# Ending of a fused layer kernel: three result tiles loaded behind a semaphore, the last expert's sums placed first

## The chip, the cores and the metric

One core of a Trainium2 chip runs the whole program. The metric is device time in microseconds of one execution, on the chip; lower is better. The kernel before has a median of 845.22 us over 3 runs (845.0 to 848.85).

## The reference, cut to what matters

The program is one layer of an encoder on 544 tokens of 1024 numbers (512 prompt tokens and 32 sample tokens), all float32: norm, pooling branch and differential attention, merge, then a mixture of 16 experts in 4 groups with the two best experts for each token, and a last norm. The change lies in the end of the experts and in the last norm:

```
for e in range(N_EXPERTS):
    hid = silu(t @ w_expert_gate[e]) * (t @ w_expert_up[e])
    y = y + combine[:, e:e + 1] * (hid @ w_expert_down[e])
x = x + y
y_prompt = rms_norm(xp, final_norm_g)      # 512 x 1024
y_sample = rms_norm(xs, final_norm_g)      #  32 x 1024
```

rms_norm divides a row by the root of its mean square plus 1e-6 and multiplies by a gain. An expert is used by about 544 * 2 / 16 = 68 tokens, and the kernel gives each one tile of up to 128 rows.

## The kernel before, in words

The kernel is written by hand, engine by engine: each engine has its own instruction list, and the order of the work is the order of these lists. Semaphores alone tie them together. SyncE and GpSimd issue transfers, TensorE multiplies, ScalarE and VectorE do the rest. Every float32 weight chunk (128 x 1024) is split in two parts: ScalarE copies the high part (L980), VectorE subtracts to get the low part (L1623), and TensorE does three products for each (L1748 to L1750).

Sums in memory. The array `acc_rows` (`sum_rows` in the trace) holds x for all 544 tokens. For each expert, GpSimd gathers the rows of its tokens (L592), the engines compute the expert, ScalarE scales the result into `yb` (L1057), and GpSimd adds it to `sum_rows` with a scatter (L605).

The last expert is treated differently. Its tokens' rows of `sum_rows` are gathered into `xg` once the scatter of the expert before has landed (L648 to L652). VectorE adds the expert's result to them in two halves of 512 columns (L1713, "the sums"), ScalarE squares the halves (L1101), and a root (L1107) and a scaling (L1725) give the finished rows of the last expert. These are written straight to the outputs by GpSimd, by row number (L664 for the prompt, L666 for the sample).

The other rows are finished tile by tile. `FINAL = (4, 0, 1, 2, 3)` is the order of the tiles; tile 4 has only the 32 sample rows ("the small tile"). SyncE loads each from `sum_rows` into `fy` (L567 for tile 4, L569 for tiles 0 to 3). ScalarE squares and sums (`final_square`, L1080) and takes the root (`final_root`, L1088), VectorE takes the reciprocal (`final_turn`, L1691) and scales into `ob` (`final_rows`, L1704, "the scaling"). SyncE writes tile 4 and tile 0 out (L573); tiles 1, 2 and 3 go out by GpSimd with a list of the rows that the last expert doesn't own (`late_rows`, L658). GpSimd's list behind the gather is: late rows of tile 1, which wait for the third scaling; a wait for both sends of SyncE and for the last expert's rows (L662, L663); the two writes L664 and L666; late rows of tiles 2 and 3. These five are "the late writes". After them each engine's queue drains and the engines meet (L132 in the trace).

`ROOTS` gives for each tile the number of roots that must be done before its reciprocal, and `LAST_SQUARES` the number of squares that VectorE waits for before it scales the sum of the first half by 1/1024 (L1719).

Before these tiles the last expert itself runs (`item(..., final=True)` on ScalarE, VectorE and TensorE). Its hidden row of 512 numbers is turned in two halves: TensorE transposes (L2204), ScalarE takes the high part (L1044), VectorE the low part (L1638). Each product with the down weights then has two banks of 512 columns; the last expert's third and fourth quarters (`down(2)`, `down(3)`) run for the first bank and then for the second, so that the first sum can start early. `warm(ACT.Sqrt)` (L714) makes ScalarE load the table for the root.

Of the kernel before, what the change touches and what calls it, by code (L numbers as in the profile page):

```python
# [37 lines left out]
ACT = mybir.ActivationFunctionType  # L38
AX = mybir.AxisListType

P = 128
# [5 lines left out]
NT = 5  # L47
# [63 lines left out]
def build(nc, a, o):  # L111
# [20 lines left out]
    with ExitStack() as ctx:  # L132
        sem = lambda n: ctx.enter_context(nc.semaphore(n))
# [172 lines left out]
        EXTRA = (ROWS - EXPERTS) // 2  # L306
        LAST_SQUARES = 3 * NT + 4
        ROOTS = (1, 2, 3, 5, 6)
        eps_added = sem("eps_added")
        fy_in = [sem(f"fy_in{i}") for i in range(NT)]  # L310
        f_out, f_rt, f_done = (sem(n) for n in ("f_out", "f_root", "f_done"))
        ids_done, f_late = sem("ids_done"), sem("f_late")
        acc_in, wgt_done, lw_mm, lw_done = sem("acc_in"), sem("wgt_done"), sem("lw_mm"), sem("lw_done")
# [102 lines left out]
        def _(sp):  # L416
# [150 lines left out]
            sp.dma_start(fy[LAST:P, 4], acc_rows[SEQ:TOK]).then_inc(fy_in[4], 16)  # L567
            for t in range(4):
                sp.dma_start(fy[:, t], acc_rows[P * t:P * (t + 1)]).then_inc(fy_in[t], 16)  # L569
# [11 lines left out]
        def _(pool):  # L581
# [59 lines left out]
            with pool.If(more > 0):  # L641
                with pool.Fori(EXPERTS // 2 - 1, ROWS // 2 - 1) as ip:
# [8 lines left out]
                                    bass.IndirectOffsetOnAxis(ap=idi[:, ROWS - 1:ROWS], axis=0),  # L651
                                    bounds_check=TOK - 1, oob_is_err=False).then_inc(g_in[0], 16)  # L652

            def late_rows(j):
# [18 lines left out]
        def _(act):  # L673
# [35 lines left out]
            def warm(function):  # L709

                warms[0] += 1
                if warms[0] > 1:
                    act.wait_ge(warm_chain, warms[0] - 1)
                nc.scalar.activation(warmed[:], eps[:], function).then_inc(warm_chain, 1)  # L714
# [305 lines left out]
            def item(ip, par, row=None, final=False):  # L1020
# [17 lines left out]
                for half in range(2):  # L1038
                    for c in ((7, 8, 9) if half == 0 else (10, 11)):
                        ahead(c)  # L1040
                    if final and half:
                        warm(ACT.Sqrt)
                    act.wait_ge(hid_mm, 2 * i + half + 1)
                    nc.scalar.activation(hh[:, 2 * half:2 * half + 2, :],  # L1044
                                         ps[:, 4, 256 * half:256 * half + 256].rearrange("p (k n) -> p k n", k=2),
                                         ACT.Copy).then_inc(hid_hi, 1)
                if final:
                    return
                ahead(12)
# [17 lines left out]
            def finish(ip):  # L1067
# [6 lines left out]
                def final_square(j):  # L1074

                    t = FINAL[j]
                    r = every if t < 4 else slice(LAST, P)
                    act.wait_ge(fy_in[t], 16)
                    roots[0] += 1
                    nc.scalar.activation(fsq[r, j % 2, :], fy[r, t, :], ACT.Square, accum_out=rsx[r, t:t + 1]).then_inc(ach, 1)  # L1080
                    squared[j] = roots[0]
# [10 lines left out]
                final_square(1)  # L1092
                act.wait_ge(f_rt, 1)
                final_square(2)
                final_root(1)
                final_root(2)
                for b in range(2):
# [4 lines left out]
                last = roots[0]  # L1102
                act.wait_ge(f_rt, 2)
                final_square(3)
                act.wait_ge(ach, last)
                act.wait_ge(rs15, 1)
                nc.scalar.activation(root15[:], sum15[:, 1:2], ACT.Sqrt, scale=1.0 / D, bias=sum15[:, 0:1]).then_inc(f_rt, 1)  # L1107
                final_root(3)
                final_square(4)
# [14 lines left out]
        def _(dve):  # L1124
# [487 lines left out]
            def item(ip, par, final=False):  # L1612
# [32 lines left out]
                hidden(1)  # L1645
                ahead(10)
                if final:
                    ahead(11)
                    hidden_lo(1)
                    return  # L1650
                hidden_lo(1)
                ahead(11)
# [27 lines left out]
            def finish(ip):  # L1680
# [13 lines left out]
                def final_turn(j):  # L1694

                    t = FINAL[j]
                    turn_root(ROOTS[j], rsx[0 if t < 4 else LAST:P, t:t + 1])

                def final_rows(j):
# [5 lines left out]
                                           op0=ALU.mult, op1=ALU.mult).then_inc(f_done, 1)  # L1705
                dve.wait_ge(gb_in, 48)
                final_turn(0)
                final_rows(0)
                dve.wait_ge(g_in[0], 16 * ip + 32)
                for b in range(2):  # L1710
                    hs = slice(512 * b, 512 * b + 512)
                    dve.wait_ge(m_mm, 24 * ip + 24 + b)
                    V.scalar_tensor_tensor(out=yb[:, 1, hs], in0=ps[:, 5 + b, :], scalar=lw[:, ROWS - 1:ROWS], in1=xg[:, 0, hs],  # L1713
                                           op0=ALU.mult, op1=ALU.add).then_inc(y15_sum, 1)
                final_turn(1)
                final_turn(2)
                final_rows(1)
                dve.wait_ge(ach, LAST_SQUARES)
                V.tensor_scalar(sum15[:, 0:1], sum15[:, 0:1], 1.0 / D, EPS, ALU.mult, ALU.add).then_inc(rs15, 1)  # L1719
                final_rows(2)  # L1720
                turn_root(ROOTS[3] - 1, root15[:])
# [570 lines left out]
```

## Time and profile before

| what | value |
|---|---|
| three runs | 845.0, 845.22, 848.85 us |
| span of the profiled execution | 843.6 us (the profile gives no other time of it) |
| TensorE busy | 821.1 us, 97% |
| VectorE busy | 588.7 us, 70% |
| ScalarE busy | 512.7 us, 61% |
| GpSimd busy | 87.6 us, 10% |
| chain that ended last | TensorE 52%, VectorE 3%, transfers 2%, ScalarE 1% |

The profile is of one execution. The span reaches from its first to its last instruction. Shares of busy time are averages over the whole program: TensorE at 97% tells of the first 828 us; in the last 15 us it does nothing. For a change in the last 40 us the chain of waits and the timelines of that stretch say more than the table. In the timelines, SPq, ACTq and POOLq are the queues of SyncE, ScalarE and GpSimd; PE is TensorE, DVE VectorE, ACT ScalarE, POOL GpSimd.

### The profile page before, as it was taken

To read this page: it belongs to the slowest core of one execution; us is meant where nothing else is said; L and a number is where in the kernel's file an instruction comes from. 1 tells how busy PE (TensorE), PEld (TensorE's weight loads), DVE (VectorE), ACT (ScalarE), POOL (GpSimd) and SP (SyncE) were. 2 spreads that over 40 slices of the span, in tenths; PEclk is the share of its full clock that TensorE was granted. 3 is DMA by queue.
4 is the path that set the end of the run, shared out by engine and by line. 5 is a ranking of instruction groups with operands and counts; after the bars stand their busy time and mean duration, and the time that the engine had idled before them with its cause. 6 is when DMAs were issued, how large, how long until landed. Compare 5 with 4: busy or idle time off the path is not lost.

```text
span 843.6 us, 15839 instructions
## 1 busy us (share of the span) xinstructions
PE 821.1 (97%) x5378; PEld 748.1 (89%) x5378; DVE 588.7 (70%) x957; ACT 512.7 (61%) x935; POOL 87.6 (10%) x76
## 2 busy tenths in 40 slices
PE   8999999999999999999999999999999999999992
PEld 7999999999999999999999888888888888888881
DVE  6373332777677768467467126999989999989995
ACT  7343313666566656565525233488888887888884
POOL 0000000000000000000000001222223322223112
PEclk9999999999999999999999999999999999999996
DMA  9632213232133213332234746699999999999925
GB/s 274 139 103 83 67 44 95 82 109 75 36 104 107 59 54 108 102 101 75 79 123 157 270 177 204 236 371 372 380 377 374 368 368 367 364 368 367 351 70 193
DMA packets 135959, 163.54 MB, mean 194 GB/s; under 512 B 18599, under 2 KB 103719, under 8 KB 135914
## 3 DMA queue, kind: packets, MB, share of 16 engines
q1 hardware_dynamic: 129674, 149.53, 52.7%
q0 software_dynamic: 5952, 12.82, 5.4%
q8 instruction: 28, 0.46, 0.2%
q10 hardware_dynamic: 288, 0.59, 0.2%
q14 instruction: 17, 0.14, 0.1%
HBM read 151.61 MB, written 20.12 MB: 204 GB/s over the span
## 4 chain that ended last, share of the span: by engine, by line
PE 52%; DVE 3%; DMA 2%; issue 1%; ACT 1%; POOLq 0%; POOL 0%; ACTq 0%
PE ps L1748 15%; PE ps L1750 15%; PE ps L1749 15%; PE ps L2182 2%; PE ps L2094 1%; DMA xg<-sum_rows,idi 1%; PE ps L2101 1%; PE ps L2204 1%; DMA sum_rows<-yb,ydn 1%; PE ps L2086 0%; PE ps L2127 0%; PE ps L2128 0%; PE ps L2025 0%; DVE wl L1144 0%; PE ps L1953 0%
## 5 line engine op out<-in xcount | busy, mean ns | idle before, releaser
L1623 DVE TENSOR_TENSOR wl<-rawM,wh 128x1024 fp32r<-128x1024 f32 x189 | 223.9, 1220 | 14.3 <-ACT wh L980 12.4
L980 ACT ACTIVATE wh<-rawM 128x1024 fp32r<-128x1024 f32 x192 | 195.8, 1057 | 6.2 <-PE ps L1750 2.8
L1748 PE MATMUL ps<-hTh,wh 128*128 128x272 f32 (+2 forms) x448 | 131.0, 292 | 1.4 <-ACT qkv L804 1.0
L1750 PE MATMUL ps<-hTh,wl 128*128 128x272 f32 (+2 forms) x448 | 129.5, 289 | 0.0
L1749 PE MATMUL ps<-hTl,wh 128*128 128x272 f32 (+2 forms) x448 | 128.9, 288 | 0.0
L1748 PE MATMUL ps<-wh,xh 128*128 128x256 f32 (+1 forms) x384 | 124.3, 324 | 0.3 <-DVE xl L1669 0.3
L1750 PE MATMUL ps<-wh,xl 128*128 128x256 f32 (+1 forms) x384 | 121.7, 317 | 0.0
L1749 PE MATMUL ps<-wl,xh 128*128 128x256 f32 (+1 forms) x384 | 121.6, 317 | 0.0
L1748 PE MATMUL ps<-wh,hTh 128*128 128x384 f32 x256 | 90.0, 352 | 0.2 <-DVE mA L1254 0.2
L1748 PEld LDWEIGHTS ps<-hTh,wh 128*128 128x128 f32 x448 | 84.3, 188 | 3.0 <-ACT qkv L804 1.3
L1750 PE MATMUL ps<-wh,hTl 128*128 128x384 f32 x256 | 86.3, 337 | 0.0
L1749 PE MATMUL ps<-wl,hTh 128*128 128x384 f32 x256 | 86.0, 336 | 0.0
L1749 PEld LDWEIGHTS ps<-hTl,wh 128*128 128x128 f32 x448 | 84.4, 188 | 0.0
L1750 PEld LDWEIGHTS ps<-hTh,wl 128*128 128x128 f32 x448 | 84.3, 188 | 0.0
L1748 PEld LDWEIGHTS ps<-wh,xh 128*128 128x128 f32 x384 | 72.1, 188 | 9.9 <-issue 3.9
L1144 DVE TENSOR_TENSOR wl<-rawA,wh 128x1024 fp32r<-128x1024 f32 (+2 forms) x41 | 47.7, 1169 | 43.5 <-ACT wh L691 43.3
L1750 PEld LDWEIGHTS ps<-wh,xl 128*128 128x128 f32 x384 | 72.4, 188 | 5.8
L1749 PEld LDWEIGHTS ps<-wl,xh 128*128 128x128 f32 x384 | 72.3, 188 | 5.8
L691 ACT ACTIVATE wh<-rawA 128x1024 fp32r<-128x1024 f32 (+2 forms) x41 | 41.1, 1018 | 45.4 <-PE ps L1750 30.1
L605 POOL DMA_INDIRECT sum_rows<-yb,ydn x15 | 37.7, 2514 | 192.4 <-issue 167.0
L614 POOL DMA_DIRECT2D h_rows<-hb x4 | 2.4, 602 | 519.5 <-DVE hb L1484 519.5
L1748 PE MATMUL ps<-wh,hh 128*128 128x512 f32 x128 | 53.2, 415 | 0.6 <-DVE hl L1638 0.6
(324 smaller groups left out, 1711.5 us busy)
## 6 DMA issues: line engine op xcount, KB each, us to landing
rawM<-in_w_expert_up SPq DMA_DIRECT2D x64, 512.0 KB, 9.2
rawM<-in_w_expert_down SPq DMA_DIRECT2D x64, 512.0 KB, 8.0
rawM<-in_w_expert_gate SPq DMA_DIRECT2D x64, 512.0 KB
rawA<-in_w_in SPq DMA_DIRECT2D x64, 192.0 KB, 3.0
rawA<-in_w_in SPq DMA_DIRECT2D x20, 512.0 KB, 5.3
rawA<-in_w_attn_branch SPq DMA_DIRECT2D x8, 512.0 KB, 3.5
rawA<-in_w_out SPq DMA_DIRECT2D x8, 512.0 KB, 4.2
x<-in_x_prompt SPq DMA_DIRECT2D x4, 512.0 KB, 6.7
```

The costliest lines, as they stand in the source:

```text
L605: pool.indirect_dma_start(acc_rows[:, :], bass.IndirectOffsetOnAxis(ap=ydn[:, par:par + 1], axis=0), yb[:, par, :], None, bounds_check=TOK ...
L691: nc.scalar.activation(split_slot(n)[0][:, 0:w], rawA[:, n % RA, 0:w], ACT.Copy).then_inc(hi_done, 1)
L980: nc.scalar.activation(wh[:, (c + 1) % S, :], rawM[:, slot, :], ACT.Copy).then_inc(m_hi, 1)
L1144: V.tensor_tensor(l[:, 0:w], rawA[:, n % RA, 0:w], h[:, 0:w].bitcast(F32), ALU.subtract).then_inc(lo_done, 1)
L1623: V.tensor_tensor(wl[:, sl, :], rawM[:, slot, :], wh[:, sl, :].bitcast(F32), ALU.subtract).then_inc(m_lo, 1)
L1748: T.matmul(out, sh, mh_, start=start, stop=False, **kw)
L1749: T.matmul(out, sh, ml_, start=False, stop=False, **kw)
L1750: return T.matmul(out, sl, mh_, start=False, stop=stop, **kw)
L2094: ins = T.matmul(ps[:, 6 + m, 20 * i:20 * i + 20], h2T[:, 4 * (s % 2) + k, :], wr[:, 4 * m + k, :], start=k == 0, stop=k == 3)
L2101: T.matmul(ps[:, bank, :], one, many, start=True, stop=True)
L2182: ins = T.transpose(ps[:, 2 + k // 4, P * (k % 4):P * (k % 4 + 1)], xg[:, par, P * k:P * k + P], id_m)
L2204: ins = T.transpose(ps[:, 4, P * k:P * k + P], hid[:, P * k:P * k + P], id_m)
```

## The change

SyncE loads tile 4 and tile 0 as before, then waits for a new semaphore `f_asked` ahead of the loads of tiles 1, 2 and 3. GpSimd raises it with an instruction of its own right behind the gather of the last expert's rows. VectorE does the two sums ahead of the reciprocal and the scaling of tile 4, and moves the reciprocal of tile 1 behind the scaling of tile 0. ScalarE takes the squares of the sums ahead of the square and root of tile 1, and the root of the last expert ahead of the square of tile 2. In the last expert, ScalarE's load of the root's table goes behind the second hidden half, and VectorE takes the second hidden half's low part ahead of the last weight split (c = 11).

```diff
--- before.py
+++ after.py
@@ -304,12 +304,12 @@
         y_out = [sem(f"y_out{i}") for i in range(2)]
         Y0 = (3 * 16, 2 * 16)
         EXTRA = (ROWS - EXPERTS) // 2
-        LAST_SQUARES = 3 * NT + 4
+        LAST_SQUARES = 3 * NT + 3
         ROOTS = (1, 2, 3, 5, 6)
         eps_added = sem("eps_added")
         fy_in = [sem(f"fy_in{i}") for i in range(NT)]
         f_out, f_rt, f_done = (sem(n) for n in ("f_out", "f_root", "f_done"))
-        ids_done, f_late = sem("ids_done"), sem("f_late")
+        ids_done, f_late, f_asked = sem("ids_done"), sem("f_late"), sem("last_gather_asked")
         acc_in, wgt_done, lw_mm, lw_done = sem("acc_in"), sem("wgt_done"), sem("lw_mm"), sem("lw_done")
         y15_sum, rs15, y15_done = sem("last_sum"), sem("last_scale"), sem("last_done")
         g_ch, s_ch = sem("gather_copy"), sem("scatter_copy")
@@ -565,7 +565,9 @@
             sp.wait_ge(m_lo, 24 * pairs - 12)
             sp.wait_ge(y_out[0], 16 * pairs + Y0[0])
             sp.dma_start(fy[LAST:P, 4], acc_rows[SEQ:TOK]).then_inc(fy_in[4], 16)
-            for t in range(4):
+            sp.dma_start(fy[:, 0], acc_rows[0:P]).then_inc(fy_in[0], 16)
+            sp.wait_ge(f_asked, 1)
+            for t in range(1, 4):
                 sp.dma_start(fy[:, t], acc_rows[P * t:P * (t + 1)]).then_inc(fy_in[t], 16)
             for j, t in enumerate(FINAL[:2]):
                 dst, r = (o["y_prompt"][0, t * P:(t + 1) * P], slice(0, P)) if t < 4 else (o["y_sample"][0], slice(LAST, P))
@@ -650,6 +652,7 @@
             pool.indirect_dma_start(xg[:, 0, :], None, acc_rows[:, :],
                                     bass.IndirectOffsetOnAxis(ap=idi[:, ROWS - 1:ROWS], axis=0),
                                     bounds_check=TOK - 1, oob_is_err=False).then_inc(g_in[0], 16)
+            pool.sem_inc(f_asked, 1)
 
             def late_rows(j):
 
@@ -1038,13 +1041,12 @@
                 for half in range(2):
                     for c in ((7, 8, 9) if half == 0 else (10, 11)):
                         ahead(c)
-                    if final and half:
-                        warm(ACT.Sqrt)
                     act.wait_ge(hid_mm, 2 * i + half + 1)
                     nc.scalar.activation(hh[:, 2 * half:2 * half + 2, :],
                                          ps[:, 4, 256 * half:256 * half + 256].rearrange("p (k n) -> p k n", k=2),
                                          ACT.Copy).then_inc(hid_hi, 1)
                 if final:
+                    warm(ACT.Sqrt)
                     return
                 ahead(12)
                 rows_hi(i + 1, 1 - par)
@@ -1090,21 +1092,21 @@
                 final_square(0)
                 final_root(0)
                 final_square(1)
-                act.wait_ge(f_rt, 1)
-                final_square(2)
                 final_root(1)
-                final_root(2)
                 for b in range(2):
                     hs = slice(512 * b, 512 * b + 512)
                     act.wait_ge(y15_sum, b + 1)
                     roots[0] += 1
                     nc.scalar.activation(sq15[:, hs], yb[:, 1, hs], ACT.Square, accum_out=sum15[:, b:b + 1]).then_inc(ach, 1)
                 last = roots[0]
-                act.wait_ge(f_rt, 2)
-                final_square(3)
+                act.wait_ge(f_rt, 1)
+                final_square(2)
+                final_root(2)
                 act.wait_ge(ach, last)
                 act.wait_ge(rs15, 1)
                 nc.scalar.activation(root15[:], sum15[:, 1:2], ACT.Sqrt, scale=1.0 / D, bias=sum15[:, 0:1]).then_inc(f_rt, 1)
+                act.wait_ge(f_rt, 2)
+                final_square(3)
                 final_root(3)
                 final_square(4)
                 final_root(4)
@@ -1644,11 +1646,10 @@
                 ahead(9)
                 hidden(1)
                 ahead(10)
+                hidden_lo(1)
                 if final:
                     ahead(11)
-                    hidden_lo(1)
                     return
-                hidden_lo(1)
                 ahead(11)
                 ahead(12)
                 rows(i + 1)
@@ -1703,20 +1704,20 @@
                     dve.wait_ge(dch, turned[ROOTS[j]])
                     V.scalar_tensor_tensor(out=ob[r, t, :], in0=fy[r, t, :], scalar=rsx[r, t:t + 1], in1=gb[r],
                                            op0=ALU.mult, op1=ALU.mult).then_inc(f_done, 1)
-                dve.wait_ge(gb_in, 48)
-                final_turn(0)
-                final_rows(0)
                 dve.wait_ge(g_in[0], 16 * ip + 32)
                 for b in range(2):
                     hs = slice(512 * b, 512 * b + 512)
                     dve.wait_ge(m_mm, 24 * ip + 24 + b)
                     V.scalar_tensor_tensor(out=yb[:, 1, hs], in0=ps[:, 5 + b, :], scalar=lw[:, ROWS - 1:ROWS], in1=xg[:, 0, hs],
                                            op0=ALU.mult, op1=ALU.add).then_inc(y15_sum, 1)
+                dve.wait_ge(gb_in, 48)
+                final_turn(0)
+                final_rows(0)
                 final_turn(1)
-                final_turn(2)
-                final_rows(1)
                 dve.wait_ge(ach, LAST_SQUARES)
                 V.tensor_scalar(sum15[:, 0:1], sum15[:, 0:1], 1.0 / D, EPS, ALU.mult, ALU.add).then_inc(rs15, 1)
+                final_rows(1)
+                final_turn(2)
                 final_rows(2)
                 turn_root(ROOTS[3] - 1, root15[:])
                 final_turn(3)
```

## Rows read from the trace of the kernel before

**Rows 1.** The chain of waits, end of the span: start us, us, what.

```profile
...
811.98 0.51 issue
812.50 0.03 POOLq L648
...
812.72 6.07 DMA sum_rows<-yb,ydn
...
819.67 8.05 DMA xg<-sum_rows,idi
...
827.75 1.41 DVE yb L1713 x2
...
```

**Rows 2.** Timeline of VectorE: start us, us, engine, line, op, out<-in [idle before].

```profile
...
822.51 2.35 DVE L1623 TENSOR_TENSOR wl<-rawM,wh 128x1024 fp32r<-128x1024 f32 x2
...
826.40 1.28 DVE L1704 SCALAR_TENSOR_TENSOR ob<-fy,rsx,gb 32x1024 f32<-32x1024 f32 x1
...
829.07 0.21 DVE L1691 RECIPROCAL rsx<-rsx 128x1 f32<-128x1 f32 x2
829.26 1.29 DVE L1704 SCALAR_TENSOR_TENSOR ob<-fy,rsx,gb 128x1024 f32<-128x1024 f32 x1
830.47 0.15 DVE L1719 TENSOR_SCALAR sum<-sum 128x1 f32<-128x1 f32 x1
830.53 1.28 DVE L1704 SCALAR_TENSOR_TENSOR ob<-fy,rsx,gb 128x1024 f32<-128x1024 f32 x1
...
831.91 1.28 DVE L1725 SCALAR_TENSOR_TENSOR yb<-yb,root,gb 128x1024 f32<-128x1024 f32 x1
...
834.50 1.28 DVE L1704 SCALAR_TENSOR_TENSOR ob<-fy,rsx,gb 128x1024 f32<-128x1024 f32 x1
```

**Rows 3.** Timeline of GpSimd.

```profile
...
819.67 1.59 POOL L650 DMA_INDIRECT xg<-sum_rows,idi  x1 [4.34 <-DMA sum_rows<-yb,ydn]
832.73 1.38 POOL L658 DMA_INDIRECT out_y_prompt<-ob,kept  x1 [11.46 <-DVE ob L1704]
834.41 0.99 POOL L664 DMA_INDIRECT out_y_prompt<-yb,idi  x1 [0.30 <-issue]
...
838.27 0.98 POOL L658 DMA_INDIRECT out_y_prompt<-ob,kept  x1 [0.31 <-issue]
```

**Rows 4.** Single lines (L1059, L663, L132): ns min/median/max, first and last start.

```profile
L1059 ACTq EVENT_SEMAPHORE  x1: 17/17/17, 531.2 to 531.2; - x1
...
L663 POOLq EVENT_SEMAPHORE  x1: 17/17/17, 833.2 to 833.2; - x1
...
L132 POOLq DRAIN  x1: 7035/7035/7035, 836.4 to 836.4; - x1
```

**Rows 5.** Timeline of ScalarE.

```profile
...
531.44 1.28 ACT L714 ACT_TABLE_LOAD   x1
...
822.85 1.28 ACT L714 ACT_TABLE_LOAD   x1
...
829.83 1.04 ACT L1080 ACTIVATE fsq<-fy 128x1024 f32<-128x1024 f32 x1
...
```

**Rows 6.** Timeline of TensorE.

```profile
...
825.26 0.50 PE L1748 MATMUL ps<-wh,hh 128*128 128x512 f32 x1 [0.58 <-DVE hl L1638]
...
827.93 0.39 PE L1750 MATMUL ps<-wh,hl 128*128 128x512 f32 x1
```

**Rows 7.** Timeline of SyncE.

```profile
...
819.20 1.85 SPq L569 DMA_DIRECT2D fy<-sum_rows  x4
...
```

**Rows 8.** Queues, 821.5-824.5 and 824.5-827.8 (packets, MB, engine share), first gathers, loads of fy.

```profile
q1 hardware_dynamic: 336, 1.24, 101.8%
...
q0 software_dynamic: 144, 0.30, 23.5%
...
xg<-h_rows,idi POOLq DMA_INDIRECT x2, 3.2
...
DMA to landing us min/median/max: 3.5/4.7/6.7
```

## The prediction

> **What bounds the kernel now.** I read the chain of waits first, then the engines' timelines over the last 40 us, then the DMA queues. Up to the last expert the chain is TensorE, which the change does not touch. From 811.7 it leaves TensorE and runs through transfers [rows 1]: the scatter of the second-to-last expert (12.72 to 18.79, times from here on after 800 us), the gather of those sums for the last tile (19.67, 8.05 us, lands 27.72), the two sums of the last expert on VectorE (27.75, 1.41 us). On VectorE's timeline the scalings of tiles 0 and 1 follow (29.26 and 30.53 [rows 2]). GpSimd waits for that third scaling, starts its first late write at 32.73, and five in all follow at one per 1.28 us up to 38.27 + 0.98 = 39.25 [rows 3]; they are issued back to back (34.41 is 0.30 after 32.73 + 1.38). GpSimd's queue then drains until 36.36 + 7.035 = 43.4, and the span ends at 43.6 [rows 4]. So the end is: third scaling + 0.9 + five writes + about 4.4, and what moves the third scaling's end moves the span one for one. The reader is to see in the chain that the small tile's scaling (L1704, 26.40 to 27.68 [rows 2]) is not on it: it fits into the time in which VectorE waits for the gather, and ends 0.04 before it lands.
>
> **The change, part by part.**
>
> *Hold of three loads.* SyncE issues tiles 0 to 3 from 19.20 to 21.05, about 0.46 each [rows 7], so tile 1 goes out at about 19.66. In the changed kernel it waits there for a semaphore that GpSimd raises behind the gather. The question is when. The increment is a queue instruction, and rows show that a queue runs ahead of its engine. ScalarE's increment at L1059 ran at 531.2, while the table load that stands before it in the program began at 531.44 [rows 4, 5]. On GpSimd the queue spent 0.51 us on the scatter (11.98), ran the next line at 12.50, and only then, at 12.72, did the engine begin to write the scatter's descriptors [rows 1]; and its wait at L663 ended at 33.2, within the write that ran from 32.73 to 34.11 [rows 3, 4]. The gather is queued once the scatter has landed (18.79) and its engine part begins at 19.67, 0.88 later, much as for the scatter (11.98 to 12.72, 0.74); so it entered the queue at about 18.93 and the increment comes at 18.93 + 0.51 = 19.44, before the gather's first descriptor. SyncE is busy with tile 0 until 19.63. It finds the semaphore raised, and the hold costs and gains nothing: bounds 0 and, for one more queue instruction and the semaphore's way, +0.1 on three loads that nobody awaits before 29.9. I take 0 for the gather's landing, 27.7.
>
> What the hold could give if it worked: from 21.5 to 24.5 the loads' queue moved 336 packets at 102% of the engines and GpSimd's none, though the gather's descriptors were written by 19.67 + 1.59 = 21.26 [rows 3]; its 144 packets ran only from 24.5 on [rows 8]. The first two gathers, with nothing beside them, landed in 3.2 us [rows 8]. So a gather ahead of three loads lands at 19.67 + 3.2 to 4.5 = 22.9 to 24.2, up to 4.8 us sooner. That is the largest gain in the diff, and rival B takes it.
>
> The Trainium skill (DMA: Bandwidth & Descriptors, section Queues, rings and completion order) says that each DMA engine takes turns between the queues that have work. By that rule the gather would have shared from 21.3 on and landed near 24, hold or not, and holding the loads would be worth nothing even if it worked. The trace disagrees on the landing (27.7, and no packet of GpSimd's in three microseconds). The sum is the same by either, since A has no gain from the hold.
>
> *Hidden half and square-root table.* Today ScalarE loads the table (22.85, 1.28 us) and only then takes the last hidden half, and TensorE waits 0.58 us and starts again at 25.26 [rows 5, 6]. The transposes that it takes are done well before (estimate 23.3: TensorE has six products of 0.233 and their fill between them and its idle time), so in the new order ScalarE takes the half at 23.3 to 23.7. VectorE finishes the first of its two weight splits (22.51, 2.35 for both) near 23.7, does the hidden low half to 24.1, and the last split to 25.3 [rows 2]. TensorE can do the third quarter of bank 0 in between; the other nine products need the last split. It now runs twelve from 25.26 to 27.93 + 0.39 = 28.32 [rows 6], one per 0.233 after the first; nine from 25.33 start their last at 25.33 + 0.34 + 7 x 0.233 = 27.30 and end at 27.7. So 0.6 us sooner. But the first sum starts only when the gather is there, 27.72, and the second follows it in order at 28.41. Both banks are ready, and the 0.6 is hidden: 0. The table load moves to 23.7 to 25.2 and pushes the small tile's square behind it; nobody needs that before 29. Bounds: 0 and -0.66 (when the gather no longer covers it).
>
> *Order on VectorE.* The sums go ahead of the small tile's reciprocal and scaling. The scaling leaves its free place under the gather and enters the chain before the third scaling. Its price: start to start of two scalings with a small operation between is 1.27 (29.26 to 30.53, with the 0.06 of L1719 at 30.47 in it); a reciprocal just ahead of the scaling that uses it costs 0.19 (29.07 to 29.26) [rows 2]. New: sums end 29.16, reciprocal 29.07, scaling of the small tile 29.26, reciprocal 30.47, sum's step 30.53, tile 0 at about 30.66, reciprocal 31.87, tile 1 at 32.06, end 33.34. Today 30.53 + 1.28 = 31.81. That is +1.5 on the third scaling; bounds +1.27 (only the scaling) and +1.6.
>
> *ScalarE.* The squares of the sums come first, then tile 1's. Today they end just before 29.83, where the next square begins (1.04 us) [rows 5]. New: tile 1's square 29.9 to 31.0, its root by 31.35; VectorE wants it at 31.87: slack 0.5. The root of the last expert follows at once, those of tiles 2 and 3 come every 1.4 us (32.9, 34.2) against 33.3 and 36. No cost; if tile 1's load came late this cover is gone (rival C).
>
> *GpSimd.* First late write at 32.73 + 1.5 = 34.25. The second also waits for the last expert's rows (31.91, 1.38 after tile 1's scaling starts [rows 2]; new 32.06 + 1.38 + 1.28 = 34.7) and for the landing of tile 0's send. That send goes out when its scaling ends, 29.26 + 1.28 = 30.54, and the wait behind it ended at 33.2 [rows 4]; it goes out at about 31.95 now, landing by 34.6. A write begins about 0.8 to 1.1 after its queue is free to take it, so 35.9 at the latest, and the engine is busy until 34.25 + 1.38 + 0.30 = 35.93. Just covered. The last tile's scaling ends at 34.50 + 1.28 + 1.5 = 37.3 [rows 2], before its write at 39.8. All five move by 1.5.
>
> **Sum.** 0 (hold) + 0 (hidden half) + 1.5 (scaling on the chain) = +1.5 us on the profiled span, 843.6 to 845.1. The profile gives the span alone and no own time of that execution; the three runs have 845.0, 845.22 and 848.85, so some 1.6 us lie around the span. 845.22 + 1.5 = 846.7.
>
> **Rivals.**
>
> *A, the forecast:* the semaphore is raised before the gather's descriptors exist; gather as now; 846.7. Chance 72%.
>
> *B, the hold works* (the increment waits for the engine, to 21.26 or later, or a shift of tenths is enough to let the gather past). The gather lands by 24.2 and TensorE sets the sums: second sum at 27.75 in place of 28.41, 0.66 sooner. 1.5 - 0.66 = +0.9, 846.1. For it: the gather did stand behind the loads. Against: rows 1 and 4 on queues ahead of their engines. Chance 16%.
>
> *C, slower: the held loads come late.* If the semaphore comes only with the gather's landing at 27.7, tile 1's load goes out at 27.75 and lands 3.5 to 4.7 later [rows 8], 31.3 to 32.4; square and root take 1.5, so VectorE gets the root at 32.8 to 33.9 in place of 31.87: a further 0.9 to 2.0, and tiles 2 and 3 at 0.5 us behind. 847.7 to 849, a little more if the sends collide with it. It decides from the point where tile 1 lands after 30.4. Chance 7%.
>
> *D, not slower:* the gather lands early and TensorE ends early enough that the sums make good the 1.5. The second sum would have to start before 28.41 - 1.5 = 26.9; nine products behind a split that ends at 25.3 put it at 27.7. It needs the last split 0.8 us sooner than the rows allow, or a shorter drain (7.035 now). 844.5 to 845.2. Chance 5%.
>
> **How the numbers follow.** The time is A's. The range holds A with its bounds (+1.27 to +1.6), B and most of C and D, with half a microsecond for the scatter of medians around (845.0 and 845.22 here): 844.7 to 848.5. A change of 0.5%, 4.2 us, is about what a measurement of this kernel can tell. Faster by that (under 841.0) has no mechanism: even the whole 4.8 of the gather is cut by TensorE's end; 2% for what I don't see. Slower by it (over 849.4) needs the upper end of C or something unseen: 4%. The rest, 94%, is within.
>
> **What would show it.** Hold: tile 1's load issued at 19.6 to 19.8 and the gather landing 8 us after its start (A), against 21.3 and 3.5 to 4.5 us (B). Hidden half: TensorE's last product ends near 27.7, its wait before 25.26 is shorter or moved, the table load stands behind the half. Order: the first scaling starts after the sums, the first late write starts 34.2 (A), 33.6 (B). The forecast is wrong if the late writes start before 33.0 or after 34.8, or if the last one is no longer followed by 4.2 us of drain.

## The result, and the profile after

The changed kernel has a median of 849.1 us over 5 runs (846.57 to 849.65), the kernel before 845.42 over 5 (845.0 to 848.85). The ratio is 1.0032, 95% interval 1.0018 to 1.0045 (estimated over all runs; the quotient of the two medians is 1.0044): slower, by 1.5 to 3.8 us, and within the half per cent that was called no measurable change. The forecast was 846.7 with a range up to 848.5. The time moved the way that was forecast and by less than half a per cent; the median of these five runs lies 0.6 us above the range. The profiled execution of the changed kernel was the fastest of the five, 846.57 (span 844.7, against 843.6), and the same program run again (11 runs, below) had a median of 847.6. So what the profile shows of the ending need not hold all of the difference of the medians.

The ending in the profile. First the chain of waits of the changed kernel, start us, us, what:

```profile
811.56 0.51 issue
812.08 0.03 POOLq L650
812.11 0.20 issue
812.30 5.97 DMA sum_rows<-yb,ydn
...
818.41 0.53 issue
818.94 0.02 POOLq L655
818.96 0.20 issue
819.16 7.88 DMA xg<-sum_rows,idi
827.04 0.03 issue
827.06 0.33 DVE yb L1711
...
828.70 1.28 DVE ob L1705
```

L655 is the new increment. GpSimd's queue ran it at 818.94; the gather's engine part began at 819.16. So SyncE had the signal before GpSimd had begun on the gather's descriptors. The gather landed 7.88 us after its start, 8.05 before [rows 1]. And the small tile's scaling (828.70) now stands on the chain.

SyncE's timeline of the changed kernel (start us, us, engine, line, op, tiles):

```profile
818.69 0.43 SPq L568 DMA_DIRECT2D fy<-sum_rows  x1
819.16 1.38 SPq L571 DMA_DIRECT2D fy<-sum_rows  x3
```

Tile 1's load goes out 0.47 us after tile 0's, as before [rows 7]: nothing was held. VectorE's timeline:

```profile
827.06 1.41 DVE L1711 SCALAR_TENSOR_TENSOR yb<-ps,lw,xg 128x512 f32<-128x512 f32 x2 [2.17 <-DMA xg<-sum_rows,idi]
828.50 0.16 DVE L1692 RECIPROCAL rsx<-rsx 32x1 f32<-32x1 f32 x1
828.70 1.28 DVE L1705 SCALAR_TENSOR_TENSOR ob<-fy,rsx,gb 32x1024 f32<-32x1024 f32 x1
830.01 0.16 DVE L1692 RECIPROCAL rsx<-rsx 128x1 f32<-128x1 f32 x1
830.09 0.13 DVE L1718 TENSOR_SCALAR sum<-sum 128x1 f32<-128x1 f32 x1
830.21 1.29 DVE L1705 SCALAR_TENSOR_TENSOR ob<-fy,rsx,gb 128x1024 f32<-128x1024 f32 x1
831.41 0.16 DVE L1692 RECIPROCAL rsx<-rsx 128x1 f32<-128x1 f32 x1
831.61 1.28 DVE L1705 SCALAR_TENSOR_TENSOR ob<-fy,rsx,gb 128x1024 f32<-128x1024 f32 x1
```

VectorE sits idle for 2.17 us until the gather is there; that is the time in which the small tile was scaled before [rows 2]. From the first sum's start to the third scaling's start it takes 831.61 - 827.06 = 4.55 us, in place of 830.53 - 827.75 = 2.78. The late writes follow, GpSimd's timeline:

```profile
833.81 1.37 POOL L661 DMA_INDIRECT out_y_prompt<-ob,kept  x1 [12.95 <-DVE ob L1705]
835.49 0.99 POOL L667 DMA_INDIRECT out_y_prompt<-yb,idi  x1 [0.31 <-issue]
```

They keep their spacing of 1.28 [rows 3], the last starts at 839.35, and the drain takes 7.01 us from 837.4 (7.035 before [rows 4]). The first late write starts 10.89 us before the span ends (10.87 before). TensorE's last product of the changed kernel:

```profile
826.92 0.40 PE L1751 MATMUL ps<-wh,hl 128*128 128x512 f32 x1
```

It ends at 827.32. In this execution everything up to the ending ran 0.42 us early (scatter's start 812.30 against 812.72), so absolute times are not to be compared. From here on I count from the start of the last scatter ("+"): TensorE ended at +15.6 before and ends at +15.0; the first sum started at +15.03 and starts at +14.76; the first late write started at +20.01 and starts at +21.51.

### The profile page after: what moved, and what is told of

Its sections match the earlier page's. It is cut to its first block, busy times and chain, and to the rows that moved or that the text cites. A ratio compares the mean times of both kernels' runs of the same rounds, so it can differ in the third digit from the quotient of the medians.

```text
span 844.7 us, 15840 instructions
## 1 busy us (share of the span) xinstructions
PE 820.3 (97%) x5378; PEld 747.5 (88%) x5378; DVE 588.7 (70%) x957; ACT 512.5 (61%) x935; POOL 87.6 (10%) x76
## 4 chain that ended last, share of the span: by engine, by line
PE 52%; DVE 3%; DMA 2%; issue 1%; ACT 1%; POOLq 0%; POOL 0%; ACTq 0%
PE ps L1749 15%; PE ps L1751 15%; PE ps L1750 15%; PE ps L2183 2%; PE ps L2095 1%; DMA xg<-sum_rows,idi 1%; PE ps L2102 1%; PE ps L2205 1%; DMA sum_rows<-yb,ydn 1%; PE ps L2087 0%; PE ps L2128 0%; DVE ob L1705 0%; PE ps L2129 0%; PE ps L2026 0%; DVE wl L1146 0%
```

## The experiments

Twelve runs, each timed beside the kernel before on the same chip; e1 to e4, e5 to e8, e9 to e11 and e12 ran on four different chips, so across these groups only the ratios are to be compared. The first late write counts most in the traces: from it to the end of the span the kernels before, changed, e1, e2, e3 and e4 have 10.83 to 10.89 us. The last three columns are of one execution each.

| kernel | ratio of times to before, 95% interval | gather, us to landing | first sum | first late write |
|---|---|---|---|---|
| before | | 8.05 | +15.03 | +20.01 |
| changed | 1.0032 (1.0018 to 1.0045) | 7.9 | +14.76 | +21.51 |
| e1 changed, again | 1.0021 (1.0012 to 1.003) | 8.1 | +15.07 | +21.81 |
| e2 order alone | 1.0033 (1.002 to 1.0046) | 8.3 | +15.27 | +22.02 |
| e3 hold alone | 1.0002 (0.9993 to 1.0011) | 8.4 | +15.44 | +20.42 |
| e4 hidden half alone | 1.0007 (0.9998 to 1.0015) | 8.0 | +15.61 | +20.59 |
| e5 before, hold that works | 1.0017 (1.0008 to 1.0026) | 4.6 | +15.01 | +19.99 |
| e6 changed, hold that works | 1.0017 (1.0008 to 1.0026) | 4.4 | +13.73 | +21.14 |
| e7 scaling between the sums | 1.0017 (1.0008 to 1.0026) | 4.6 | +13.75 | +20.37 |
| e8 small tile on GpSimd | 1.0041 (1.0027 to 1.0055) | 4.7 | +13.72 | +22.05 |
| e9 copy, no hold | 0.9995 (0.9986 to 1.0005) | 8.1 | +15.08 | +20.06 |
| e10 before, held by hidden half | 1.0009 (1.0001 to 1.0018) | 7.7 | +14.99 | +19.97 |
| e11 changed, held by hidden half | 1.001 (1.0001 to 1.0019) | 6.8 | +13.74 | +21.12 |
| e12 small tile third | 1.0044 (1.003 to 1.0058) | 8.4 | +15.47 | +21.44 |

**e1, the changed kernel again.**

> The changed kernel once more, unedited. Its five runs had a median 3.7 us above the kernel before, its own profiled run only 1.1 us of span. Theory A (the change costs its scaling on the chain, +1.5 us; the rest is scatter of single executions): the median comes out 1 to 2.5 us above the kernel before, and a profile shows the third scaling about 20.6 us after the start of the scatter before it (19.1 in the kernel before). Rival (the change has a second cost of 1 to 2 us outside the ending, in the loop over experts): median again 3 to 4 us above, and the scatter of the second-to-last expert starts later than 812.7.

Measured: 847.6 (11 runs, 846.92 to 848.56) against 845.72 (29 runs), +1.9 us, interval 1.0 to 2.5. As theory A has it. The third scaling starts 832.40 - 812.80 = 19.60 after the scatter; the expectation gave 20.6 and "19.1 in the kernel before", which were numbers added wrongly (it is 17.8 before; 17.8 + 1.5 is 19.3). The scatter started at 812.80, 0.08 from before: no second cost ahead of the ending in this execution. Executions differ ahead of the ending too: over the profiles here the last scatter starts between 812.24 (e8) and 814.17 (e11).

**e2, the order alone.** On the kernel before, only this and the matching order of ScalarE:

```diff
-                dve.wait_ge(gb_in, 48)
-                final_turn(0)
-                final_rows(0)
                 dve.wait_ge(g_in[0], 16 * ip + 32)
...
+                dve.wait_ge(gb_in, 48)
+                final_turn(0)
+                final_rows(0)
                 final_turn(1)
-                final_turn(2)
-                final_rows(1)
...
+                final_rows(1)
+                final_turn(2)
                 final_rows(2)
```

> Only the new order of sums, squares and roots on VectorE and ScalarE; loads and hidden half as before. Theory A: the whole loss is here, +1.5 us (third scaling starts 1.5 later after the scatter's start; median about 846.9 against 845.4). Rival (the loss comes from the hold or the hidden half): 0.

Measured: 848.68 against 845.72; interval 1.7 to 3.9 us. VectorE's timeline of e2:

```profile
828.27 1.41 DVE L1710 SCALAR_TENSOR_TENSOR yb<-ps,lw,xg 128x512 f32<-128x512 f32 x2 [2.78 <-DMA xg<-sum_rows,idi]
829.90 1.28 DVE L1704 SCALAR_TENSOR_TENSOR ob<-fy,rsx,gb 32x1024 f32<-32x1024 f32 x1
832.81 1.29 DVE L1704 SCALAR_TENSOR_TENSOR ob<-fy,rsx,gb 128x1024 f32<-128x1024 f32 x1
```

First sum to third scaling is 832.81 - 828.27 = 4.54. The whole loss is in this part. Its first late write is 2.0 us later than before, 1.76 by the order and the rest by a gather of 8.3 us; the interval of the time lies above the 1.5 that was expected.

**e3, the hold alone.**

```diff
+            sp.dma_start(fy[:, 0], acc_rows[0:P]).then_inc(fy_in[0], 16)
+            sp.wait_ge(f_asked, 1)
-            for t in range(4):
+            for t in range(1, 4):
...
+            pool.sem_inc(f_asked, 1)
```

> Only the semaphore between the gather and the loads of tiles 1 to 3. Theory A: the increment runs ahead of GpSimd's engine, tile 1's load still goes out 0.46 us after tile 0's, the gather lands 7.9 to 8.1 us after its engine part starts, time 0 +- 0.3 us. Rival B: the gather lands 3.3 to 4.5 us after its start and waits for nothing; time still 0, because VectorE and TensorE are not ready before 827.7, so the trace decides and not the time.

Measured: 845.68 against 845.72, interval -0.6 to +0.9 us. Tile 1's load 0.47 us behind tile 0's (819.06, 819.53), gather 8.4. The hold holds nothing, as A has it.

**e4, the hidden half alone.**

```diff
-                    if final and half:
-                        warm(ACT.Sqrt)
...
                 if final:
+                    warm(ACT.Sqrt)
                     return
...
+                hidden_lo(1)
                 if final:
                     ahead(11)
-                    hidden_lo(1)
                     return
-                hidden_lo(1)
```

> Only the root's table load behind the second hidden half and the low half ahead of the last weight split. Theory A: TensorE ends 0.6 us sooner, the first sum still starts when the gather lands, time 0 +- 0.3 us (the small tile's scaling may start 0.3 us later and push the sums by as much). Rival: it gains the 0.6.

Measured: 845.82 against 845.72, interval -0.2 to +1.3 us. VectorE's timeline of e4:

```profile
826.38 0.16 DVE L1689 RECIPROCAL rsx<-rsx 32x1 f32<-32x1 f32 x1 [1.51 <-ACT rsx L1087]
826.57 1.28 DVE L1702 SCALAR_TENSOR_TENSOR ob<-fy,rsx,gb 32x1024 f32<-32x1024 f32 x1
827.89 1.41 DVE L1711 SCALAR_TENSOR_TENSOR yb<-ps,lw,xg 128x512 f32<-128x512 f32 x2
```

The bracket of the expectation is what the trace shows, with 0.6 us in place of 0.3. The root of the small tile is late, its scaling starts at +14.29 (+13.68 before), and the sums start behind it at +15.61, although the gather had landed (8.0 after 819.10, 827.1). With the small tile ahead of the sums the later table load is a small loss in the trace and no gain; the time can't tell it from nothing.

**e5, a hold that works, on the kernel before.** The increment becomes an instruction of GpSimd's engine, which stands in line behind the gather's descriptors; the rest is e3's edit:

```diff
+            pool.tensor_copy(ydn[:, 0:1], idi[:, 0:1]).then_inc(f_asked, 1)
```

> The kernel before, with a hold that works: the semaphore is raised by a small copy on GpSimd's engine behind the gather, so it can't come before the gather's descriptors are written. Theory (the loads ahead of it are what the gather waits behind): tile 1's load goes out about 2 us after the gather's start, the gather lands 3.3 to 4.5 us after its start in place of 8. Rival (round turns between queues, or the gather is slow by itself): it still lands 6 to 8 us after. In time nothing either way, 0 +- 0.3 us: VectorE's scaling of the small tile ends at about 15.0 us after the scatter's start and TensorE's second bank at 15.6.

GpSimd's and SyncE's timelines of e5:

```profile
819.66 1.46 POOL L652 DMA_INDIRECT xg<-sum_rows,idi  x1 [4.49 <-DMA sum_rows<-yb,ydn]
821.12 1.04 POOL L655 COPY ydn<-idi 128x1 int32<-128x1 int32 x1
832.55 1.38 POOL L661 DMA_INDIRECT out_y_prompt<-ob,kept  x1 [10.39 <-DVE ob L1707]
834.53 1.94 POOL L667 DMA_INDIRECT out_y_prompt<-yb,idi  x1 [0.60 <-issue]
```

```profile
819.18 0.43 SPq L568 DMA_DIRECT2D fy<-sum_rows  x1
822.19 1.27 SPq L571 DMA_DIRECT2D fy<-sum_rows  x3
```

Tile 1's load goes out 2.5 us after the gather's start, and the gather lands in 4.6 us in place of 8.05. In the queue view of 821.5 to 824.5, where GpSimd's queue had moved nothing before [rows 8], it now moves its 144 packets:

```profile
q0 software_dynamic: 144, 0.30, 38.6%
q1 hardware_dynamic: 103, 0.36, 44.4%
```

So the gather did wait behind the loads, and rival B's mechanism is real; the change just does not set it off. The sums start at +15.01 as before, because the small tile's scaling ends there. The time, though, was expected unchanged and is 846.92 against 845.43, interval 0.7 to 2.2 us. The profiled execution (846.58) has it in one place: the second late write takes 1.94 in place of 0.99, behind a gap of 0.60 in place of 0.30, which is 1.2 us on all that follow. Whether this is what the median shows stays open; see e9 and e10.

**e6, the changed kernel with that hold.** The same line in place of `pool.sem_inc(f_asked, 1)`.

> The changed kernel with the same working hold. Rival B of the prediction made real: the second sum starts when TensorE ends, about 15.05 us after the scatter's start, in place of 15.4 to 15.75; the first late write about 21.15 after it, in place of 21.5 to 21.8 (20.0 in the kernel before). Time +1.0 to +1.3 us against the kernel before: still slower, as the small tile's scaling stays on the chain. If instead the hold was the whole point, it would come out at or below the kernel before.

VectorE's timeline of e6:

```profile
826.13 0.75 DVE L1711 SCALAR_TENSOR_TENSOR yb<-ps,lw,xg 128x512 f32<-128x512 f32 x1 [1.14 <-PE ps L1751]
827.45 0.75 DVE L1711 SCALAR_TENSOR_TENSOR yb<-ps,lw,xg 128x512 f32<-128x512 f32 x1 [0.57 <-PE ps L1751]
```

The releaser of both sums is now TensorE. Second sum at +15.05, first late write at +21.14, both as expected to 0.01; that is 1.13 after the kernel before. Time 847.55 against 845.43, interval of the ratio 0.7 to 2.2 us; the second late write is long here too (1.90), so the time holds more than the order.

**e7, the scaling between the two sums.** e5 with the hidden half's change, and on VectorE the small tile's reciprocal and scaling between first and second sum.

> Working hold, the hidden half's change, squares and roots as before, and on VectorE: first sum, then the small tile's reciprocal and scaling, then the second sum. Estimate: first bank ready at 13.6 after the scatter's start, small tile's root at 14.0, scaling 14.6 to 15.9, second sum 15.9 to 16.6 (it ended at 16.4 in the kernel before). Time 0 +- 0.4 us against the kernel before; the loss of the changed kernel is gone, since the scaling lies in the time before the second bank.

First sum +13.75, scaling +14.73, second sum +16.04 to +16.79; it ended at +16.44 before. First late write at +20.37: 1.1 us better than the changed kernel, 0.36 worse than before. The time, 846.89 against 845.43 (interval 0.7 to 2.2 us), misses the 0 +- 0.4 that was expected. Its profile has a long second late write as well (1.57 us, behind a wait of 0.97 for tile 0's send).

**e8, the small tile's scaling on GpSimd.** e6, with two products of 32 x 1024 on GpSimd in place of VectorE's scaling.

> The changed kernel with the working hold, and the small tile's scaling taken off VectorE: GpSimd, idle from the gather to the first late write, does it in two products (32 x 1024 each). Only the reciprocal stays, between the two sums. If the scaling on VectorE's chain is the whole loss, then the first late write comes 19.3 to 19.5 us after the scatter's start (21.5 to 21.8 changed, 20.0 before) and the time is 0.5 to 0.7 us under the kernel before. Rival: GpSimd's products take longer than the 6 us they have, or slow VectorE beside them, and the gain turns into a loss.

A miss, by the rival. GpSimd and VectorE in e8:

```profile
827.08 1.89 POOL L667 TENSOR_TENSOR ob<-fy,rsx 32x1024 f32<-32x1024 f32 x1 [5.25 <-DVE rsx L1719]
829.06 3.21 POOL L669 TENSOR_TENSOR ob<-ob,gb 32x1024 f32<-32x1024 f32 x1
```

```profile
828.46 1.60 DVE L1713 SCALAR_TENSOR_TENSOR ob<-fy,rsx,gb 128x1024 f32<-128x1024 f32 x1
830.37 0.17 DVE L1700 RECIPROCAL rsx<-rsx 128x1 f32<-128x1 f32 x1 [0.31 <-ACT rsx L1098]
830.57 2.78 DVE L1713 SCALAR_TENSOR_TENSOR ob<-fy,rsx,gb 128x1024 f32<-128x1024 f32 x1
```

The scalings beside GpSimd's products took 1.60 and 2.78 us in place of 1.28. First late write +22.05, 848.67 against 845.43. The Trainium skill (SBUF — State Buffer, section SBUF: two separate sides) says that a VectorE instruction with two SBUF inputs and a GpSimd instruction that reads SBUF lock a shared pair of ports against each other for a whole instruction. The trace agrees: the first product ends at 828.97 and the scaling of 828.46 at 830.06, 1.09 later; the second product ends at 832.27 and the scaling of 830.57 at 833.35, 1.08 later. Both scalings end as if they had begun only when the product was done.

**e9, the copy without the hold.**

> The kernel before with the small copy on GpSimd behind the gather, and nobody waiting for it: loads as in the kernel before. The three kernels with a working hold had a second late write of 1.6 to 1.9 us (1.0 in the kernel before) and a longer gap ahead of it, 1.2 us in all. Theory (the copy as such costs this, as an instruction of another kind between GpSimd's indirect transfers): second late write again 1.9 us, time +1.2 us. Rival (the later loads cost it): second late write 0.99 us, time 0 +- 0.3.

A mixed result. The profile shows the long second late write again with the loads as in the kernel before:

```profile
833.25 1.38 POOL L660 DMA_INDIRECT out_y_prompt<-ob,kept  x1 [10.47 <-DVE ob L1706]
835.19 1.97 POOL L666 DMA_INDIRECT out_y_prompt<-yb,idi  x1 [0.56 <-issue]
```

So it goes with the copy and not with late loads: the five kernels with the copy have 1.57 to 1.97, those without it have 0.99, save e12, where the second late write waits for a send and takes 1.65. But the timed ratio is 0.9995, 0.9986 to 1.0005, where 1.2 us would be 1.0014. The profiled execution of e9 was among its slower ones (847.17, median 846.41). What the copy has to do with a write 13 us later, and why e9's median does not show it where e5's shows 1.5, stays open.

**e10 and e11, a hold without any instruction of GpSimd.** SyncE waits for the low part of the first hidden half of the last expert:

```diff
+            sp.wait_ge(hid_lo, 4 * pairs - 1)
```

> The kernel before, with tiles 1 to 3 held by a semaphore that is there anyway: the low part of the last expert's first hidden half, which VectorE ends 8.4 us after the scatter's start. GpSimd's list is as in the kernel before. Theory: the gather lands 4.4 to 5 us after its start in place of 8, the late writes are 1.28 apart as before, and the time is 0 +- 0.3 us, since the small tile's scaling and TensorE set the sums at 15.0 to 15.1 after the scatter's start. Rival (late loads cost the late writes something): +1.2 us.

GpSimd's and SyncE's timelines of e10:

```profile
819.54 1.65 POOL L652 DMA_INDIRECT xg<-sum_rows,idi  x1 [4.28 <-DMA sum_rows<-yb,ydn]
821.08 1.27 SPq L571 DMA_DIRECT2D fy<-sum_rows  x3
```

Tile 1's load goes out 1.54 us after the gather's start, and the gather lands in 7.7 us, not 4.4 to 5: a miss. The gather's descriptors were being written until 819.54 + 1.65 = 821.19. The queues show a late landing of another kind than before. From 821.5 to 824.5, where GpSimd's queue had moved nothing [rows 8], it moves 88 of its 144 packets, and from 824.5 to 827.8 the other 56, small ones:

```profile
q1 hardware_dynamic: 148, 0.54, 49.9%
q0 software_dynamic: 88, 0.26, 32.1%
...
q0 software_dynamic: 56, 0.04, 5.9%
```

So the two queues ran side by side, most of the bytes were there early, and the last packets came late. The late writes are 1.28 apart, first at +19.97. Time 847.01 against 846.28, interval 0.1 to 1.5 us, though its profiled execution, the fastest of eleven (845.39), has the span of the kernel before, 843.6. Late loads with the copy (e5) and late loads alone (e10) both have a higher median, and the copy alone (e9) has not. So by the times it may be the late loads that cost something, though no profile shows where.

> The changed kernel with the same hold in place of the semaphore behind the gather. Theory: sums as with the working hold, the second one 15.05 after the scatter's start; small tile's scaling on the chain; first late write about 21.15 after the scatter's start, late writes 1.28 apart; time +1.1 us against the kernel before (+1.8 with the hold as in the change). Rival: a hold that works makes up for the order, time 0 or below.

Measured for e11: load 1.57 us after the gather's start, landing in 6.8. That is soon enough: the first sum starts at +13.74, released by the gather, and the second at +15.03, released by TensorE. First late write +21.12 against the 21.15 expected, writes 1.28 apart. Time 847.81 against 846.28, interval 0.1 to 1.6 us. With the other runs this gives a scale: with tile 1's load 0.0 us behind the gather's start the gather lands in 7.9 to 8.4 us, with 1.5 to 1.6 in 7.7 and 6.8, with 2.5 to 2.6 in 4.4 to 4.7.

**e12, the small tile third.** The changed kernel, with the small tile's reciprocal and scaling behind tile 1's:

```diff
-                final_turn(0)
-                final_rows(0)
                 final_turn(1)
...
                 final_rows(2)
+                final_turn(0)
+                final_rows(0)
```

> The changed kernel with the small tile's reciprocal and scaling moved from between the sums and tile 0 to behind tile 1 (GpSimd's first late write then waits for the second scaling, and SyncE sends tile 0 first). Theory (the place of this one scaling is the whole of the loss at the first late write): the first late write goes back to 5.0 us after the first sum's start, 19.8 to 20.1 after the scatter's start (21.5 and 21.8 in the changed kernel, 20.0 before). But the second late write waits for the small tile's send to land: its scaling ends at about 20.4, the send lands 2.0 us later, so the second write starts at about 23.3 (21.7 before, 23.2 to 23.5 changed), and the time stays 1.5 to 1.9 us above the kernel before: the chain has another link at the same length. Rival (something else in the new order costs the time): the first late write stays at 21.5 or later.

VectorE and GpSimd of e12:

```profile
829.66 1.27 DVE L1705 SCALAR_TENSOR_TENSOR ob<-fy,rsx,gb 128x1024 f32<-128x1024 f32 x1
831.61 0.16 DVE L1692 RECIPROCAL rsx<-rsx 128x1 f32<-128x1 f32 x1 [0.68 <-ACT rsx L1090]
831.81 1.28 DVE L1705 SCALAR_TENSOR_TENSOR ob<-fy,rsx,gb 128x1024 f32<-128x1024 f32 x1
```

```profile
834.02 1.49 POOL L661 DMA_INDIRECT out_y_prompt<-ob,kept  x1 [12.88 <-DVE ob L1705]
837.93 1.65 POOL L667 DMA_INDIRECT out_y_prompt<-yb,idi  x1 [2.42 <-DMA out_y_sample<-ob]
```

The first late write did not go back to 5.0 us after the first sum; it is 5.97, and with a gather of 8.4 us it stands at +21.44, next to the rival's 21.5. VectorE waits 0.68 us for the root of tile 1: in the new order ScalarE squares the sums first, and tile 1's square and root come after. The rest of the 1 us is this tile's reciprocal, which the change puts just ahead of its scaling (0.2), and 0.1 ahead of tile 0's scaling. So the change has a second loss of about 1 us in it, hidden in the changed kernel by the first. ScalarE's timeline of the changed kernel has this root ready at 830.59, and VectorE asks for it only at 831.41:

```profile
830.30 0.29 ACT L1090 ACTIVATE rsx<-rsx,eps 128x1 f32<-128x1 f32 x1
```

No run puts ScalarE's old order back to show this alone. The small tile's scaling ends at +22.02 (20.4 expected) and its send lands 2.5 us later (2.0 expected), so the second late write starts at +25.35 and not at 23.3. The time is 849.86 against 845.82, +3.7 us by the ratio. The claim that the scaling's place is the whole loss falls in this form: with the scaling gone from there, ScalarE's root takes over.

No version beat the kernel before.

## Why the prediction was right, and where it was off

*Hold, 0.* Right, and for the reason given: the increment ran on the queue at 818.94, 0.53 us after the gather was queued (predicted 0.51) and 0.22 before the gather's engine part (predicted 0.23). e3 shows the part alone at 1.0002. The Trainium skill (Perfetto Trace Analysis, section DMA Instruction — SWDGE (GPSIMD)) says the same of any such transfer: the queue is free for the next instruction once it has handed the transfer over, before the descriptors are made. The trace agrees in the two times just given.

*The gather's possible gain, landing in 3.2 to 4.5.* e5 to e8 have 4.4 to 4.7: a little past the upper end. What the prediction drew from the Trainium skill's rule of turns (DMA: Bandwidth & Descriptors, section Queues, rings and completion order), that a hold would be worth nothing, did not come at the landing: 8.05 without, 4.6 with. The rule itself is not refuted, as e10's queues did run side by side from 821.5 to 824.5; why the gather's packets took no turn in these 3 us of the kernel before is open. Rival B's price was +0.9; with a working hold the first late write is 1.13 later than before (e6), so this price is short by 0.23, about as much as the order's term below.

*Hidden half.* TensorE's end was forecast 0.6 sooner; it is +15.0 in place of +15.6, and the table load stands behind the half (823.33 against 822.92). The first sum is still released by the gather, as forecast. The 0 is not quite right in the profiled execution: there the gather was 0.27 early, the second sum started at +15.43, and TensorE's old end, +15.6, would have held it by some 0.2 us (an estimate from these times). With the scaling left first, which the prediction did not price, e4 shows a loss of 0.6 us by the small tile's root.

*Order, +1.5.* The mechanism was right and the term was too small: first sum to third scaling grew by 4.55 - 2.78 = 1.77, where my list gave 32.06 - 27.75 = 4.31, so 1.53. The step that missed is the spacing around the small tile. I gave its reciprocal the start that a full tile's has (1.32 after the first sum) and the next reciprocal 1.21 after the scaling's start; the trace has 1.44 and 1.31. The two changes between the small tile's rows and full ones cost 0.11 to 0.12 each. In the profiled execution the gather started and landed a little sooner than before (first sum at +14.76, before +15.03), so the first late write moved by 1.50 after all. That it met the forecast is luck; in e1, with the first sum at +15.07, it moved by 1.80.

*ScalarE, slack 0.5.* The root was ready at 830.59, VectorE wanted it at 831.41: slack 0.8. The cover held in the changed kernel, as forecast; The prediction priced what happens if tile 1's load is late, and not that the cover itself is the moved scaling. e12 shows a wait of 0.68 us for this root once that scaling is gone.

*GpSimd.* All five writes moved together, spacing and drain unchanged, as forecast; the second write was just covered.

*Sum and range.* +1.5 forecast. By trace it is 1.5 and 1.8 (e1), and 2.0 with the order alone (e2). By time it is 1.5 to 3.8 in the first five runs, 1.0 to 2.5 in e1 and 1.7 to 3.9 in e2; all three intervals hold 1.8. The median of 849.1 was above the range because I gave medians half a microsecond of scatter, and those of the same kernel differ by more: 849.1 over five runs and 847.6 over eleven. That was the second mis-sized term. What lifts the medians of the first five runs and of e2 (+3.7 and +3.0) above what their traces show is open. The 1.6 us around the span came from a profile and a median of different executions; in one execution it is about 1.8 (846.57 against 844.7). The sum does not depend on it.

## What to carry to other kernels

A semaphore that GpSimd's queue raised behind a gather said that the gather was handed over, not that its descriptors existed. To hold others behind such a transfer, wait for something that the engine itself does later, check the order of the issues in the trace, and time what is added: each kernel here with a hold that worked was slower than the kernel before. Before an operation is moved from an idle stretch to behind a wait, read what covers it now: work done under the gather was free, and behind it a scaling of 1.28 us cost 1.77 with what goes around it. And when one link is taken off a chain, look for the next: here ScalarE's root came 0.7 us late once the scaling was out of the way.

## What I had not expected of the hardware

- An indirect gather of 0.30 MB whose descriptors were finished 0.1 us after the next load was issued still landed late (e10, 7.7 us). With the load issued 1.1 us after the descriptors were finished it landed in 4.6 (e5). Being issued 1.5 us ahead was not enough; how much later the load has to be, between these two, no run shows.
- VectorE lost 0.11 us when it went from the small tile, whose rows start at partition 96, to a full one: start to start of a scaling and what follows is 1.31 (828.70 to 830.01) in place of 1.20 (830.21 to 831.41). No run tells where the rows start from how many they are. The Trainium skill (VectorE: DVE Perf Modes, section Two Vector instructions with no wait between them) has this as a rule: an instruction whose operand starts in another group of 32 partitions is held until the earlier ones have finished. The trace agrees: 828.70 + 1.28 = 829.98, and the next starts at 830.01.
- Two products of 32 x 1024 on GpSimd stretched VectorE's scaling from 1.28 to 2.78 us (e8).
- A copy of one column on GpSimd went with a second late write of 1.57 to 1.97 us in place of 0.99, some 13 us later, in five profiles of five (e5 to e9). The time of e9, with nothing but the copy, does not show it.
